# Sixteen 32x32 tiles in place of four 64x64 quadrants for the expert value sums of a two-layer hybrid decoder

## What was changed

A slot's sum before: the diagonal is 64 wide, and four products of 64 rows by 64 columns, each over 512 elements of V, go to two PSUM banks. After: the diagonal is 32 wide, and sixteen products of 32 rows by 32 columns, each over 256 elements, go to four banks; the strip of tokens gives the bank, the quarter of the channels gives the partitions. The samples' slots use four products of 128 rows by 8 columns. The V rows lie in memory in another order of their eight 128-channel blocks. The sums of the first and the second token tile share banks 0 to 3, so the second is opened once the first has been copied out, and the turned index blocks move to banks 6 and 7. Waits and places around these points are moved accordingly.

```diff
-SUM_BANK = (0, 2, 0)
-TURNED_BANK = (0, 2)
+STRIP = 32
+STRIPS = P // STRIP
+STRIP_COLS = D // STRIPS
+INDEX_BANK = (6, 7)
...
-        dg = carve(SLOT, HD)
+        dg = carve(SLOT, STRIP)
...
-                def weighted(k, tt):
+                def strip(n):
+                    return slice(STRIP * n, STRIP * n + STRIP)
+
+                def weighted(k):
 
                     take(e, dg_full[k], 1)
-                    for half in range(2):
-                        for q in range(2):
-                            m = mm(ps[chunk(q ^ half), SUM_BANK[tt] + half, :], dg[chunk(q), k, :], row(k)[chunk(q), D + 512 * half:D + 512 * half + 512],
+                    for turn in range(STRIPS):
+                        for r in range(STRIPS):
+                            c = (r + turn) % STRIPS
+                            at = D + STRIP_COLS * c
+                            m = mm(ps[strip(c), r, 0:STRIP_COLS], dg[strip(r), k, :], row(k)[strip(r), at:at + STRIP_COLS],
                                    start=False, stop=False, skip_group_check=True)
+                    m.then_inc(row_free[k], 1)
+
+                def weighted_samples(k):
+
+                    take(e, dg_full[k], 1)
+                    for c in range(STRIPS):
+                        at = D + STRIP_COLS * c
+                        m = mm(ps[STRIP * c:STRIP * c + NS, 0, STRIP_COLS:2 * STRIP_COLS], dg[:, k, 0:NS], row(k)[:, at:at + STRIP_COLS],
+                               start=False, stop=False, skip_group_check=True)
                     m.then_inc(row_free[k], 1)
...
                 with e.Fori(0, 2) as i:
                     up_slots(2)
                 close_banks(4, 5, 6, 7)
-                open_banks(6, 7)
-                gate_slots(0, True)
-                gate_slots(0)
                 slots_turned(1)
-                with e.Fori(0, 2) as i:
-                    gate_slots(0)
-                close_sum(0)
-                e.wait_ge(S("act_step"), step("act_it1"))
-                open_sum(2, 3)
-                gate_slots(1)
-                for half in range(2):
-                    turned(0, half, half + 1)
+                open_banks(6)
+                gate_slots(True)
                 with e.Fori(0, 3) as i:
-                    gate_slots(1)
+                    gate_slots()
+                close_sum()
+                gate_slots(opens=True)
+                with e.Fori(0, 3) as i:
+                    gate_slots()
                 gates_turned(1)
                 for k in range(SLOT):
-                    weighted(k, 1)
+                    weighted(k)
+                    if k in (1, 3):
+                        turned(0, k // 2, 1)
...
-                    act(dg[:, k, :], C("channel"), ACT.Copy, scale=hgg[:, k:k + 1]).then_inc(dg_full[k], 1)
+                    w = STRIP if kind == "strip" else NS
+                    act(dg[:, k, 0:w], C(kind, w), ACT.Copy, scale=hgg[:, k:k + 1]).then_inc(dg_full[k], 1)
...
-        uv=np.concatenate([a["peer_u"].reshape(L * EXPERTS, D), a["peer_v"].reshape(L * EXPERTS, D)], 1))
+        uv=np.concatenate([a["peer_u"].reshape(L * EXPERTS, D), a["peer_v"].reshape(L * EXPERTS, 2, 4, P).transpose(0, 2, 1, 3).reshape(L * EXPERTS, D)], 1))
```

More of the change, by code:

```diff
@@ L139, in constants @@
     t["channel"] = (p[:, None] % HD == np.arange(HD)[None]).astype(float)
+    t["strip"] = (p[:, None] % STRIP == np.arange(STRIP)[None]).astype(float)
     t["chunkstart"] = np.tile((np.arange(SEQ) % CH != 0).astype(float), (P, 1))
@@ L167 @@
         "sp_out sp_fin sp_dfin dve_ix dve_xa").split()
-ARENA = 22208
+ARENA = 22176
 def build(nc, A, O):
@@ L1036, in open_sum, with close_sum @@
                         mm(bank(b, 1), nothing, nothing[:, 0:1], start=True, stop=False, skip_group_check=True)
-                def close_sum(tt):
-                    mm(bank(SUM_BANK[tt] + 1, 1), nothing, nothing[:, 0:1], start=False, stop=True, skip_group_check=True).then_inc(S("pe_acc"), 1)
+                def close_sum():
+                    mm(bank(STRIPS - 1, 1), nothing, nothing[:, 0:1], start=False, stop=True, skip_group_check=True).then_inc(S("pe_acc"), 1)
                 def turned(tt, half, ready):
                     e.wait_ge(S("act_acc"), ready)
-                    for kt in range(4):
-                        m = e.transpose(ps[:, TURNED_BANK[tt] + half, kt * P:kt * P + P], xtok[:, tt, (4 * half + kt) * P:(4 * half + kt) * P + P], C("ident"))
+                    for n in range(4):
+                        m = e.transpose(ps[:, 4 + half, n * P:n * P + P], xtok[:, tt, (4 * half + n) * P:(4 * half + n) * P + P], C("ident"))
                     m.then_inc(S("pe_xa"), 1)
@@ L1066, in up_slots @@
                     for s in range(24):
-                        weighted(s % SLOT, 0)
+                        weighted(s % SLOT)
                         up_products(left + s * n // 24, left + (s + 1) * n // 24)
@@ L1074, in slots_turned @@
                     for n, src in enumerate((ix_f[:, 0, :], ix_f[:, 1, :], gate_f[:, tt, :])):
-                        m = e.transpose(ps[:, 2 + tt, n * P:n * P + P], src, C("ident"))
+                        m = e.transpose(ps[:, INDEX_BANK[tt], n * P:n * P + P], src, C("ident"))
                     m.then_inc(S("pe_step"), 1)
@@ L1084, in gates_turned, with gate_slots @@
                     m.then_inc(bank_full[6 + u], 1)
-                def gate_slots(tt, first=False):
+                def gate_slots(first=False, opens=False):
                     for k in range(SLOT):
-                        weighted(k, tt)
+                        if not (opens and k == 0):
+                            weighted(k)
                         u, part = divmod(k, 4)
@@ L1096, in gate_slots @@
                             m.then_inc(bank_full[4 + u], 1)
+                        if opens and k == 0:
+                            e.wait_ge(S("act_acc"), 1)
+                            open_sum(*range(STRIPS))
+                            weighted(k)
                         if part == 2 and not (first and u == 0):
@@ L1103, in down_slots @@
                     for s in range(n):
[L1104 to L1107, removed]
+                        if s < n - SLOT:
+                            weighted(s % SLOT)
+                        else:
+                            weighted_samples(s % SLOT)
+                        if s == n - 1:
+                            mm(ps[96:96 + NS, 0, STRIP_COLS:STRIP_COLS + 1], nothing[:, 0:NS], nothing[:, 0:1], start=False, stop=True, skip_group_check=True)\
+                                .then_inc(S("pe_acc"), 1)
                         for j, dt in [divmod(m_, KT) for m_ in range(s * DENSE * KT // n, (s + 1) * DENSE * KT // n)]:
@@ L1110, in down_slots @@
                                 take(e, w_full[j % UB], 16)
-                            m = mm(bank(4 + dt // 2, SEQ, SEQ * (dt % 2)), ub[:, j % UB, dt * P:dt * P + P], hd[:, j, :],
+                            at = (2 * (dt % 4) + dt // 4) * P
+                            m = mm(bank(4 + dt // 2, SEQ, SEQ * (dt % 2)), ub[:, j % UB, at:at + P], hd[:, j, :],
                                    start=False, stop=False, skip_group_check=True)
@@ L1114, in down_slots @@
                                 m.then_inc(w_free[j % UB], 1)
-                e.wait_ge(S("act_ps"), 6)
-                open_sum(0, 1)
                 e.wait_ge(S("act_xt"), 2)
@@ L1120, in _ @@
                 up_products(0, LEAD * KT)
+                e.wait_ge(S("act_ps"), 6)
+                e.wait_ge(S("act_xt"), 3)
+                open_sum(*range(STRIPS))
                 up_slots(0, LEAD * KT)
                 up_slots(1)
+                take(e, bank_free[INDEX_BANK[0]], 1)
                 slots_turned(0)
@@ L1126, in _ @@
                 close_banks(4, 5, 6, 7)
-                open_banks(6, 7)
-                gate_slots(0, True)
-                gate_slots(0)
                 slots_turned(1)
-                with e.Fori(0, 2) as i:
-                    gate_slots(0)
-                close_sum(0)
-                e.wait_ge(S("act_step"), step("act_it1"))
-                open_sum(2, 3)
-                gate_slots(1)
-                for half in range(2):
-                    turned(0, half, half + 1)
-                with e.Fori(0, 3) as i:
-                    gate_slots(1)
+                open_banks(6)
+                gate_slots(True)
+                with e.Fori(0, 3) as i:
+                    gate_slots()
[3 more added lines that the diff above has]
+                    gate_slots()
                 gates_turned(1)
                 for k in range(SLOT):
-                    weighted(k, 1)
+                    weighted(k)
+                    if k in (1, 3):
+                        turned(0, k // 2, 1)
                 close_banks(6, 7)
+                e.wait_ge(S("dve_xa"), 1)
                 open_sum(4, 5, 6, 7)
@@ L1147, in _ @@
```

(56 more changed lines are left out.)

## What the kernel has to compute

```python
def block(args):                       # x: token rows, eb: 128 experts of each, gb: their gates
    xb, eb, gb = args
    hid = jax.nn.gelu(jnp.einsum('nkd,nd->nk', U[eb], xb).astype(jnp.float32), approximate=False)
    return jnp.einsum('nk,nkd->nd', (hid * gb).astype(xb.dtype), V[eb])
```

## The kernel as it stood

| | before |
|---|---|
| device time, median of 3 runs | 2160.42 us (2159.62 to 2161.98) |
| span of the profiled execution | 2153.5 us |
| PE busy | 2009.5 us (93%) |
| VectorE (DVE) busy | 1424.3 us (66%) |
| ScalarE (ACT) busy | 859.9 us (40%) |
| GpSimd (POOL) busy | 744.0 us (35%) |
| row fetches (queue q0) | 389.07 MB, 47.8% of 16 DMA engines' span |
| weights and the rest (q1) | 174.07 MB, 22.3% |
| mean granted TensorE clock | 0.985 |

### Its profile

The page is one execution under the profiler, slowest core; times in us unless marked ns, Lnnn a source line. Parts: engine busy times, 40 slices in busy tenths (PEclk is TensorE's granted clock), DMA queues, the critical chain, the costliest instruction groups (busy, mean ns, idle before and its releaser), DMA issues.

```text
span 2153.5 us, 38184 instructions
## 1 busy us (share of the span) xinstructions
PE 2009.5 (93%) x13140; PEld 1225.1 (57%) x13140; DVE 1424.3 (66%) x3431; ACT 859.9 (40%) x2484; POOL 744.0 (35%) x658
## 2 busy tenths in 40 slices
PE   7998999999999888999999999999999998799997
PEld 6777777864444223544478777888544442234454
DVE  3425556589998998544442345755899989975545
ACT  2221222154455775333332203221554458743333
POOL 0400000035555776455222000000455557754542
PEclk9999999999999999999999999999999999999999
DMA  7330333669999999999853203436799999999995
GB/s 285 118 119 2 122 120 118 251 231 332 336 358 379 366 350 359 369 371 393 330 192 117 100 6 118 148 120 252 274 327 363 371 384 352 366 380 392 370 385 239
DMA packets 121547, 568.77 MB, mean 264 GB/s; under 512 B 42504, under 2 KB 44712, under 8 KB 61864
## 3 DMA queue, kind: packets, MB, share of 16 engines
q0 software_dynamic: 76032, 389.07, 47.8%
q1 hardware_dynamic: 43648, 174.07, 22.3%
q10 hardware_dynamic: 1696, 3.45, 0.4%
HBM read 724.58 MB, written 6.58 MB: 340 GB/s over the span
## 4 chain that ended last, share of the span: by engine, by line
PE 61%; DVE 19%; issue 8%; DMA 6%; ACT 4%; POOL 1%; another core or an unknown queue 0%; SPq 0%; DVEq 0%; ACTq 0%; POOLq 0%
PE ps L1030 13%; PE ps L1111 12%; PE ps L611 10%; PE ps L676 6%; PE ps L1059 4%; DVE arena L2124 4%; PE ps L943 3%; PE ps L957 3%; DMA ring<-in_uv,arena 3%; DMA arena<-in_uv,arena 3%; PE ps L982 2%; DVE arena L2149 1%; DVE arena L2017 1%; DVE arena L2008 1%; PE ps L620 1%
## 5 line engine op out<-in xcount | busy, mean ns | idle before, releaser
L1555 POOL DMA_INDIRECT arena<-in_uv,arena x264 | 339.1, 1284 | 271.2 <-PE ps L1030 223.1
L1555 POOL DMA_INDIRECT ring<-in_uv,arena x264 | 313.8, 1189 | 261.2 <-PE ps L1030 212.7
L2124 DVE SCALAR_TENSOR_TENSOR arena<-ring,arena 128x1024 bf16<-128x1024 f32 x264 | 320.3, 1224 | 119.3 <-DMA ring<-in_uv,arena 113.4
L2124 DVE SCALAR_TENSOR_TENSOR arena<-arena 128x1024 bf16<-128x1024 f32 x264 | 319.5, 1223 | 117.1 <-DMA arena<-in_uv,arena 110.0
L1030 PE MATMUL ps<-arena 64*64 64x512 f32 x2112 | 292.7, 626 | 40.1 <-ACT arena L1447 39.9
L1030 PE MATMUL ps<-ring,arena 64*64 64x512 f32 x2112 | 288.5, 618 | 35.2 <-ACT arena L1447 32.9
L1445 ACT ACTIVATE arena<-arena 128x1 f32<-128x1 f32 x528 | 105.8, 200 | 500.6 <-DVE arena L2124 500.0
L1545 POOL COPY arena<-arena 128x8 uint32 (+1 forms) x66 | 40.9, 620 | 695.8 <-DVEq L2091 695.4
L1111 PEld LDWEIGHTS ps<-hold,ub 128*128 128x128 f32 x1024 | 180.0, 189 | 160.2 <-issue 142.8
L1111 PE MATMUL ps<-hold,ub 128*128 128x256 f32 x1024 | 268.1, 397 | 0.0
L676 PE MATMUL ps<-xn,ring 128*128 128x264 f32 x1024 | 244.5, 397 | 5.0 <-ACTq L1283 3.0
(11 more groups left out here) (452 smaller groups left out, 2421.8 us busy)
## 6 DMA issues: line engine op xcount, KB each, us to landing
ring<-in_w SPq DMA_DIRECT2D x84, 1024.0 KB, 5.0
ub<-in_uv SPq DMA_DIRECT2D x64, 512.0 KB, 7.7
ub<-in_ud SPq DMA_DIRECT2D x48, 512.0 KB, 7.6
hold<-in_ud SPq DMA_DIRECT2D x16, 512.0 KB, 6.1
ring<-in_uv,arena POOLq DMA_INDIRECT x264, 9.1
arena<-in_uv,arena POOLq DMA_INDIRECT x264, 9.4
ub<-in_w SPq DMA_DIRECT2D x4, 1024.0 KB, 8.9
hold<-in_st SPq DMA_DIRECT2D x2, 2048.0 KB
```

Source lines behind the costliest of these rows:

```text
L1555: e.indirect_dma_start(out=row(k), out_offset=None, in_=A["uv"], in_offset=bass.IndirectOffsetOnAxis(ap=ix[:, par, k:k + 1], axis=0), **sk ...
L2124: stt(prod[:, n % 2, :], u, 1.0, xtok[:, tt, :], ALU.mult, ALU.mult, accum_out=hid[:, k:k + 1]).then_inc(S("dve_hid"), 1)
```

## Timing with the edit

Run time went up by 0.77%.

The changed kernel takes 2178.31 us (median; 2168.22 to 2183.64), the kernel before 2161.35 us in the same comparison. The ratio is 1.0077, with a 95% interval of 1.0059 to 1.0094: slower, by about 17 us or 0.8%.

A forecast was written before the change was run, and what follows sets the result against it. TensorE alone would allow 45 us a layer from 0.27 us less a slot, but the DMA engines' row supply caps it at 17; two thirds, 11 a layer or 22 in all, gives 2138 us, range 2098 to 2164.

The forecast's parts named there:

- a value sum of 0.75 us: Up and down stages, on TensorE: two 0.25 us records in each tile, sixteen tiles together, plus 0.25 us for starts; before 1.02.
- for 32 starts in place of 8 I add an estimated 0.25 us: Each slot's value sum on TensorE: the extra instruction starts add 0.25 us to 0.5 us of streaming, making 0.75 us.
- the same bytes still have to come: Row fetches in the three stages: unchanged bytes through DMA engines already 95%, 97% and 99% busy, limiting the gain.
- idle shares: DMA engines at unchanged service: 10.5, 4.5 and 2 us in the three stages, so at most about 17 us a layer gained.
- the prediction's side remark: DMA packets: if they are served faster when more wait, more of the 45 us a layer shows.
- The last fetch of a layer: Layer end, 15.31 us long after TensorE's last ring slot: stays, or may grow as the queue before the DMA engines lengthens.
- The way to the other side: Small tiles don't overlap: 1.2 us a sum, 30 us more a layer, about 2220 us; chance of slower 0.18.

## Review

### Why the prediction was wrong

The prediction was 2138 us, in a range of 2098 to 2164, with a chance of 0.18 for slower; the kernel took 2178.31 us against 2161.35. It expected a value sum of 0.75 us in place of 1.02, and that the supply of rows would let 22 us of this through.

**The main cause: more instructions than were brought in time.** Sixteen products a slot in place of four raise the matmul records of the run from 13,140 to 25,408 and TensorE's code queue from 95 packets to 186. The code comes through the same 16 DMA engines as the expert rows, which are over 90% busy in these stages. Again and again TensorE, with nothing else to wait for, stood still until 1.2 to 1.5 us after a code packet had landed: 16 times, up to 2.74 us, 17.5 us in all, and 3.6 and 4.3 us more where a loop turns. While it stands, no row buffer is freed and the next row fetch goes out late. About 19 us of these 25 lie on the chain of work that ended last. In the gate stage the DMA engines' share fell from 97% to 93%; with a sum as short, made of four products, it stayed at 96%. What shows the cause is the number of products, changed alone. In the old order, with the old 64x64 tiles and a sum cut to half its elements, four products a slot gave 2140.99 us and no such stop; the same elements in sixteen products gave 2164.61 us and 31 stops of 27.7 us together. The split sum is also 0.03 us longer, but 0.43 us off each sum had brought only 19 us, so by that rate 0.03 us is an estimated 1 to 2 us. With the 32x32 tiles, eight products a slot (the other eight left out) gave 2150.62 us and no such stop, sixteen 2178.31 us. And with only the U half of every row fetched, so that the DMA engines had room, the changed kernel loaded the same 186 packets without one such stop and was 70.6 us faster than the old one with the same cut (one run each).

The Trainium skill, "Runtime: NRT & Kernel Launch", section "Instruction fetch mechanics", says that code comes in blocks of 16 KiB over a DMA queue of the engine's own, and that the cost of crossing from one block to the next is "mostly hidden". The size agrees with this trace: 3.05 MB in 186 packets is 16.4 KB each. That it is hidden held in the kernel before, and did not hold in the changed one.

**The step that failed** is the price of the additional instructions: "for 32 starts in place of 8 I add an estimated 0.25 us". It priced them as time on TensorE alone. On TensorE they cost less than that: the sum took 0.646 us in the median, where 0.75 was forecast. What they cost in getting there was put at nothing without a reason; "the same bytes still have to come" left out 1.5 MB of code, little in volume but late. In its place the runs showed about 24 us (four against sixteen products of the same elements) to 28 us (eight against sixteen small tiles). A second term put at nothing, the moved waits and banks, cost about 5 us: with 64x64 tiles put back into the new order the kernel took 2165.49 us, ratio 1.0024. Without these two, the old kernel with a short sum took 2140.99 us, near the 2138 forecast, though its sum was shorter than the forecast one.

**The forecast of what a short sum is worth came out near in total, and partly by luck.** The prediction let the DMA engines cap the gain at 17 us a layer, from their idle shares (10.5 us in the up stage, 4.5 in the gate stage, 2 in the down stage), and took two thirds, 22 us in all. The old kernel with its sum cut to 0.593 us gained 18.8 us (2140.99 against 2159.82), though its sum was shortened by 0.43 us and not by the 0.27 forecast. And the gain came from elsewhere: in the traces, over both layers, 13.2 us in the down stage, 2.4 in the up stage and none in the gate stage. In the down stage the rows came faster at a DMA share that was full before (398 GB/s against 384 between 860 and 1048 us); that was the prediction's side remark, that packets may be served faster when more of them wait. In the up stage the DMA share fell from 95% to 93% with the short sum, and with half the row bytes the small tiles brought 0.7 us there, so the rows are not its cap. In the down stage they are: with half the row bytes it became 64 us shorter with the small tiles.

**The last fetch of a layer** was expected to stay or grow: it grew from 15.31 to 18.54 us in the first layer.

**The way to the other side** was named as tiles that don't overlap, 1.2 us a sum and 2220 us. The side was right, the mechanism was not: the tiles overlap, as 0.646 us a sum shows.

**What was not foreseen beside it.** With more idle time, TensorE's mean granted clock fell from 0.985 to 0.951, with 216 us at half clock in place of 66, which looked like the cause at first. It is not the main one: the short sum in the old order had 276 us at half clock and was faster, and eight small tiles a slot had 245 us and took 28 us less than sixteen. A filling product behind each sum cut the time at half clock to 162 us and left the kernel at 2185.48 us, but it is work of its own. What the lower clock costs by itself no run shows.

**What stays open.** The changed kernel takes 37 us more than the old order with a sum about as short. About 5 us are the order's and 24 us the number of products, by the runs that changed one of these; the 8 us or so that are left were not taken apart. The traces do not show when a block of code was asked for, so whether it waited behind row packets or was asked for too late is not known; that the stops depend on the row traffic is. That the two waits at the loop's turn are for code is read from their place, 1.59 and 2.08 us behind a code packet, and from their absence with eight small tiles a slot.

### What to carry to other kernels

Before a product is split into smaller tiles, count the instructions that this adds for each unit of time, and look at how busy the DMA engines are at that moment, because the code comes through them too. Here splitting paid 70.6 us where they had room, with half the row bytes, and lost 17 us where they were full. The sign in the trace was an engine that stops in the middle of a run of like instructions with "issue" as its releaser, shortly behind a packet of the instruction queue; and a cut that shortens the work without adding instructions tells at once what the shorter work alone would be worth.

### What the runs showed of the hardware

- Sixteen 32x32 tiles do work side by side: 32 records of 256 elements took 0.646 us in all, against 0.593 us for eight such records in four 64x64 quadrants.
- Code that comes late stopped TensorE for up to 4.09 us at a time (in the changed kernel with a filling product behind each sum), and here only while the DMA engines were nearly full: 186 packets gave 16 late starts with whole rows (93 to 99% DMA share in the three stages) and none with half the row bytes (65 to 83%).
- A turn of a long loop seems to wait for code even with lighter DMA traffic: with half the row bytes the two waits at the up stage's loop were 2.2 and 3.1 us, with whole rows 3.6 and 4.3 us, and with half as many small tiles a slot there was none.
- TensorE ran 216 us of the changed kernel at half clock, 1.2 GHz, against 66 us before, with idle time in front of it. Kernels with more time at half clock, 245 and 276 us, were faster than this one.
